# Projection tiles between the heads of attention, and gates kept in DRAM, in a hybrid decoder layer

**Profile.** One profiled execution on the slowest core, in us unless ns is written; L12 is line 12 of the kernel. 1 busy time (PEld: TensorE's weight loads), 2 busy tenths in 40 slices (PEclk: granted clock), 3 DMA queues, 4 the chain that ended last, 5 costly groups with the idle time before them and its releaser, 6 DMA issues.

```text
span 2314.0 us, 27272 instructions
## 1 busy us (share of the span) xinstructions
PE 2157.7 (93%) x9578; PEld 1678.8 (73%) x9578; DVE 1610.0 (70%) x1605; ACT 1269.0 (55%) x1309; POOL 190.0 (8%) x128
## 2 busy tenths in 40 slices
PE   6989998899999999968999999999999999999991
PEld 4778786577777788866777777777777777777771
DVE  5231315665666233457999999999999998999985
ACT  4342323454555432135777777777777776777761
POOL 0000000032022000000001010000010110101002
PEclk9989697799999999979999999999999999999996
DMA  7121200312202424236999999999999999999985
GB/s 228 37 82 37 82 18 1 110 55 73 91 24 87 183 100 170 90 110 243 365 346 365 367 366 347 371 358 363 358 363 366 360 362 354 352 355 368 353 326 191
DMA packets 233465, 530.82 MB, mean 229 GB/s; under 512 B 12135, under 2 KB 23711, under 8 KB 233344
## 3 DMA queue, kind: packets, MB, share of 16 engines
q1 hardware_dynamic: 220784, 485.41, 58.8%
q0 software_dynamic: 6912, 25.17, 2.9%
q10 hardware_dynamic: 5712, 19.47, 2.1%
HBM read 504.21 MB, written 25.79 MB: 229 GB/s over the span
## 4 chain that ended last, share of the span: by engine, by line
PE 45%; issue 20%; DMA 13%; DVE 13%; ACT 7%; POOL 1%; DVEq 0%; ACTq 0%; SPq 0%; POOLq 0%
DMA raw<-in_w_dram 12%; PE bank L502 12%; PE bank L503 11%; PE bank L504 11%; DVE wlo L491 6%; ACT whi L486 4%; PE bank L1211 1%; DVE arena L924 1%; PE bank L1319 1%; PE bank L1346 1%; PE bank L1182 1%; PE bank L1821 1%; PE bank L1247 1%; PE bank L1199 1%; PE bank L1814 1%
## 5 line engine op out<-in xcount | busy, mean ns | idle before, releaser
L491 DVE TENSOR_TENSOR wlo<-raw,whi 128x2048 fp32r<-128x2048 f32 x444 | 1012.8, 2294 | 346.3 <-ACT whi L486 345.6
L486 ACT ACTIVATE whi<-raw 128x2048 fp32r<-128x2048 f32 x444 | 847.6, 1915 | 258.9 <-DMA raw<-in_w_dram 127.1
L502 PE MATMUL bank<-whi,t_hi 128*128 128x512 f32 x1312 | 526.6, 401 | 18.0 <-DVE t_lo L1697 13.4
L504 PE MATMUL bank<-whi,t_lo 128*128 128x512 f32 x1312 | 513.8, 392 | 0.0
L503 PE MATMUL bank<-wlo,t_hi 128*128 128x512 f32 x1312 | 513.6, 391 | 0.0
L502 PEld LDWEIGHTS bank<-whi,t_hi 128*128 128x128 f32 x1312 | 255.3, 195 | 91.5 <-issue 43.1
L504 PEld LDWEIGHTS bank<-whi,t_lo 128*128 128x128 f32 x1312 | 255.4, 195 | 50.6
L503 PEld LDWEIGHTS bank<-wlo,t_hi 128*128 128x128 f32 x1312 | 255.8, 195 | 46.9 <-issue 1.0
L502 PE MATMUL bank<-t_hi,whi 128*128 128x512 f32 x608 | 245.1, 403 | 4.3 <-DVE arena L860 2.0
L503 PE MATMUL bank<-t_lo,whi 128*128 128x512 f32 x608 | 240.9, 396 | 0.0
L504 PE MATMUL bank<-t_hi,wlo 128*128 128x512 f32 x608 | 240.4, 395 | 0.0
(11 more groups left out here) (238 smaller groups left out, 2107.1 us busy)
## 6 DMA issues: line engine op xcount, KB each, us to landing
raw<-in_w_dram SPq DMA_DIRECT2D x384, 1024.0 KB, 7.2
raw<-in_w_in_dram SPq DMA_DIRECT2D x42, 1024.0 KB, 7.0
y_d<-arena ACTq DMA_DIRECT2D x32, 512.0 KB, 7.5
raw<-in_w_branch_ssm_dram SPq DMA_DIRECT2D x8, 1024.0 KB, 7.0
raw<-in_w_in_dram SPq DMA_DIRECT2D x8, 512.0 KB, 5.3
yt_d<-arena SPq DMA_DIRECT2D x16, 256.0 KB, 2.3
arena<-yt_d SPq DMA_DIRECT2D x4, 1024.0 KB, 6.8
raw<-in_w_out_dram SPq DMA_DIRECT2D x4, 1024.0 KB, 5.0
```

The lines of the kernel that those rows point to most:

```text
L486: nc.scalar.activation(whi[:, g.slot], raw[:, g.slot], ACT.Copy).then_inc(hi_done, 1)
L491: nc.vector.tensor_tensor(wlo[:, g.slot], raw[:, g.slot], whi[:, g.slot].bitcast(F32), ALU.subtract).then_inc(lo_done, 1)
L502: nc.tensor.matmul(ps, a_hi, b_hi, start=start, stop=False)
L504: return nc.tensor.matmul(ps, a_lo, b_hi, start=False, stop=stop)
```

**Old kernel.**

| what | value |
|---|---|
| median of 3 runs (lowest, highest) | 2307.15 us (2297.97, 2311.53) |
| profiled execution, its own time | 2315.8 us |
| span of its profile | 2314.0 us |
| PE, PEld, DVE, ACT, POOL busy | 93%, 73%, 70%, 55%, 8% |
| mean granted TensorE clock | 0.95 |
| HBM read, written | 504.21 MB, 25.79 MB |

**Task.**

```python
def hybrid_mixer(h, ...):                       # h: 512 tokens x 1024, float32
    proj = h @ w_in
    q, k, v, z, xbc, dt_raw, gate_logits = split(proj)      # q, k, v: 3 groups x 8 heads x 64; gates: 2 x 1024
    for gi, (window, dilation) in enumerate(((128, 1), (512, 4), (2048, 16))):
        o, l = dilated_window_attention(q[gi], k[gi], v[gi], rel_bias[gi], window, dilation)
    mix_w = softmax(stack(lses), axis=0)                    # over the 3 groups
    attn = sum(mix_w[..., None] * stack(outs), axis=0)
    y_attn = attn @ w_branch_attn                           # 512 -> 1024
    xs, bm, cm = split(silu(causal_depthwise_conv(xbc, conv_w, conv_b)))
    y = ssd_chunked(xs, softplus(dt_raw + dt_bias), -exp(a_log), bm, cm) + d_skip * xs   # 4 groups, chunks of 128
    y = group_rmsnorm(y * silu(z)) * ssm_norm_w
    y_ssm = y @ w_branch_ssm                                # 2048 -> 1024
    gates = sigmoid(gate_logits + gate_bias)
    return (gates[0] * y_attn + gates[1] * y_ssm) @ w_out

x = x + hybrid_mixer(rmsnorm(x, norm_mix), ...)
x = x + moe_ffn(rmsnorm(x, norm_ffn), ...)      # top 4 of 32 experts, clamped SwiGLU
return rmsnorm(x, norm_final)
```

**Patch.** Groups 1 and 2's q, k, v tiles are computed between the heads of the group before (12 tiles each), and the 16 gate tiles between the heads of group 2 (9), after the transposed rows (3) and in the merge (4). There, k and v of group 1 have a buffer of their own, which shares its room with `u_hi` and `u_lo`. Scores stay two heads ahead; a head's values come after its own transposes and a tile. ScalarE writes gate tiles with their bias added, GpSimd stores each to DRAM (16 x 256 KB), and SyncE reads them back in two halves at the end of the state-space part, where ScalarE takes the sigmoid of a half in one instruction. The share rows are spread by one matmul of 128 columns of weights in place of two of 64. The `attn`, `ssm` and `out` panels use other banks, so that `attn` can follow the last chunk.

```diff
+        with nc.sbuf_tensor("u_plain", [P, 8, SEQ], F32) as u_plain:
+            pass
...
+        k_of = [k_t, u_plain[:, 0:4], k_t]
+        v_of = [v_t, u_plain[:, 4:8], v_t]
...
         for g in range(NG):
             panels += [("q", g, 4, 2, "act"), ("k", g, 4, 2, "act"), ("v", g, 4, 2, "act")]
+        panels += [("gate", i, 4, 2, "act") for i in range(4)]
...
-        panels += [("gate", i, 4, 2, "act") for i in range(4)]
...
+        def fill_tiles(g):
+
+            if g < NG - 1:
+                return [(name, g + 1, j) for name in ("q", "k", "v") for j in range(4)]
+            return [("gate", i, j) for i in range(4) for j in range(4)]
+
+        def fill_at(g, h):
+
+            first = 1 + h + (sum(1 for b in PAIRED if b < h) if g < NG - 1 else 0)
+            return [first, first + 1] if g < NG - 1 and h in PAIRED else [first]
+
+        def fill_bank(g, m):
+            return 0 if g == 0 else (0, 3)[m % 2]
```

With `PAIRED = (1, 3, 5)`. SyncE, at the end of the state-space part:

```diff
+            sp.wait_ge(y_chunk, TT * NSG)
+            sp.wait_ge(yt_saved[0], 16 * 2 * (NSG - 1))
+            sp.wait_ge(yt_saved[1], 16 * 2 * (NSG - 1))
+            rows_again(0)
+            sp.wait_ge(gate_saved, 16 * 8)
+            sp.wait_ge(gate_late_saved, 16 * 8)
+            gates_again(0)
+            sp.wait_ge(gsq_done, TT * NSG)
+            rows_again(1)
             spill(NSG - 1)
...
+            rows_again(2)
+            sp.wait_ge(yt_saved[0], 16 * 2 * NSG)
+            sp.wait_ge(yt_saved[1], 16 * 2 * NSG)
+            sp.wait_ge(gate_in, 16)
+            gates_again(1)
+            load_panel(order["ssm", 2])
+            load_panel(order["ssm", 3])
+            sp.wait_ge(yb_lo, 1)
+            rows_again(3)
```

ScalarE (VectorE has the same order, with `split_lo`):

```diff
+            def filled(g, m):
+
+                tile_out(*fill_tiles(g)[m], fill_bank(g, m))
+                granule = next_granule(*fill_tiles(g)[m])
+                if granule:
+                    split_hi(act, granule)
...
                 exponentials(0)
+                filled(g, 0)
                 for h in range(HPG):
                     n = HPG * g + h
-                    if h < HPG - 1:
-                        exponentials(h + 1)
...
+                    if h < HPG - 1:
+                        exponentials(h + 1)
+                    for m in fill_at(g, h):
+                        filled(g, m)
+
...
+            def gates_on(half):
+                act.wait_ge(gate_in, 16 * half + 16)
+                nc.scalar.activation(gates[:, half], gates[:, half], ACT.Sigmoid).then_inc(gate_on, 1)
+
+            ahead(order["ssm", 0])
+            ahead(order["ssm", 1])
             rows_back(0, t_hi[:, 0:4], first_of["attn", 0])
+            for f in range(4):
+                turned(NSG - 1, f)
+            gates_on(0)
             rows_back(1, t_hi[:, 4:8], first_of["attn", 0])
```

TensorE:

```diff
                 scores(0)
                 scores(1)
+                filled(g, 0)
                 for h in range(HPG):
                     turn_probs(h)
-                    if h:
-                        values(h - 1)
+                    at = fill_at(g, h)
+                    filled(g, at[0])
+                    values(h)
                     if h < HPG - 2:
                         scores(h + 2)
-                values(HPG - 1)
-
-
-            pe.wait_ge(u_out, 4 * NG)
+                    for m in at[1:]:
+                        filled(g, m)
+
...
+            for m in range(9, 12):
+                filled(NG - 1, m)
...
-            bc_panel(0)
-            pe.wait_ge(share_ready, 1)
+            pe.wait_ge(share_ready, 2)
             for hp in range(4):
                 for g in range(NG):
                     n = NG * hp + g
                     if n >= 4:
                         pe.wait_ge(share_used, n - 3)
-
-                    for half in range(2):
-                        m = nc.tensor.matmul(bank[64 * half:64 * half + 64, n % 4],
-                                             bc(ident[0:HPG, 2 * hp + half:2 * hp + half + 1], [(0, 64)]),
-                                             e_row[:, g], start=True, stop=True)
-                    m.then_inc(share_psum, 1)
+                    nc.tensor.matmul(bank[:, SHARE_BANK[n % 4]], head_of[:, P * hp:P * hp + P], e_row[:, g], start=True,
+                                     stop=True).then_inc(share_psum, 1)
+                filled(NG - 1, 12 + hp)
+            bc_panel(0)
...
-            for i in range(4):
-                panel("gate", i, from_h,
-                      (lambda j: wait_out(pe, "gate", i - 1, j)) if i else (lambda j: pe.wait_ge(y_chunk, TT * NSG)),
-                      (lambda j: [turned(NSG - 1, f) for f in range(4)] if j == 0 else None) if i == 0 else None)
```

More of the change, by code:

```diff
@@ L213, in build @@
         z_row = merge(SEQ, parts=HPG)
+        head_of = merge(4 * P, parts=HPG)
         ssd = Region(0, ARENA)
@@ L235, in build, with gate_row @@
         sp = [y_turn[0][:, i * 128:(i + 1) * 128].rearrange("p (t h) -> p t h", t=TT) for i in range(4)]
-        gates = Region(4096, 4096 + 8192)(2, KD, SEQ)
-        y_back = [Region(0, 2048)(4, SEQ), Region(2048, 4096)(4, SEQ), Region(12288, 14336)(4, SEQ)]
+        gates = Region(6144, 6144 + 8192)(2, KD, SEQ)
+        y_back = [Region(0, 2048)(4, SEQ), Region(2048, 4096)(4, SEQ), Region(4096, 6144)(4, SEQ)]
+        k_of = [k_t, u_plain[:, 0:4], k_t]
+        v_of = [v_t, u_plain[:, 4:8], v_t]
+        prob_rows = [p.rearrange("p a b -> p (a b)") for p in prob_t]
+        late_rows = [prob_rows[0][:, 512:1024], prob_rows[1][:, 512:1024], prob_rows[0][:, 0:512], prob_rows[1][:, 0:512]]
+        def gate_row(f):
+            return u_plain[:, f] if f < 8 else late_rows[f % 4]
         small = sb("small", [P, 176])
@@ L333, in wait_out, with next_granule @@
             eng.wait_ge(*out_at[key])
+        PAIRED = (1, 3, 5)
+        ROW_BANK = (2, 4, 5, 6, 7, 1)
+        SHARE_BANK = (1, 2, 4, 5)
+        OUT_BANK = (4, 5, 2, 3, 0, 1, 6, 7)
+        def fill_tiles(g):
[7 more added lines that the diff above has]
+            return 0 if g == 0 else (0, 3)[m % 2]
+        def next_granule(name, i, j):
+            ahead = panel_granules(order[name, i] + 1)
+            if (name, i) == ("gate", 3):
+                xs = panel_granules(order["xs", 0])
+                ahead += [xs[0], None, xs[1]]
+            return ahead[j] if j < len(ahead) else None
         def group_tokens(row, g, t=None):
@@ L413, in mixer_loads, with load_bias @@
             sp.wait_ge(bias_saved, 16)
-            for g in range(NG):
+            def load_bias(g):
                 if g:
@@ L420, in mixer_loads @@
                     .then_inc(bias_in, 16)
[L421 to L424, removed]
+            load_bias(0)
+            for i in range(3, 8):
+                load_panel(i)
+            load_bias(1)
+            for i in range(8, 11):
+                load_panel(i)
+            load_bias(2)
+            for i in range(11, order["z", 0]):
+                load_panel(i)
+            i = order["z", 0]
             for g in range(NSG):
@@ L431, in mixer_loads @@
                 for _ in range(3):
-                    if i < order["gate", 0]:
+                    if i < order["attn", 0]:
                         load_panel(i)
@@ L436, in mixer_loads, with rows_again, gates_again @@
                     spill(g - 1)
-            load_panel(order["gate", 0])
-            load_panel(order["gate", 1])
-            spill(NSG - 1)
[L440 to L446, removed]
+            for i in range(order["attn", 0], order["ssm", 2]):
+                load_panel(i)
+            def rows_again(g):
+                sp.dma_start(y_back[g % 3], yt_d[g].rearrange("f p s -> p f s")).then_inc(yb_in[g % 3], 16)
+            def gates_again(half):
+                sp.dma_start(gates[:, half], gate_d[half].rearrange("f p s -> p f s")).then_inc(gate_in, 16)
+            sp.wait_ge(y_chunk, TT * NSG)
[7 more added lines that the diff above has]
+            rows_again(1)
+            spill(NSG - 1)
+            rows_again(2)
[7 more added lines that the diff above has]
+            rows_again(3)
+            for i in range(order["ssm", 4], len(panels)):
                 load_panel(i)
-                if i == order["ssm", 1]:
-                    sp.wait_ge(yb_lo, 1)
-                    sp.dma_start(y_back[0], yt_d[3].rearrange("f p s -> p f s")).then_inc(yb_in[0], 16)
             sp.wait_ge(yb_lo, NSG)
@@ L600, in dt_copies, with tile_out @@
                     .then_inc(dt_out, 1)
-            for g in range(NG):
[L603 to L621, removed]
+            def tile_out(name, i, j, from_bank):
+                wait_tile(act, name, i, j)
+                if name == "q":
+                    nc.scalar.activation(q_t[i][:, j].rearrange("p (t i) -> p t i", t=TT),
+                                         turned_tokens(bank[:, from_bank], i), ACT.Copy,
+                                         scale=HEAD_DIM ** -0.5).then_inc(act_out, 1)
+                elif name == "gate":
+                    f = 4 * i + j
```

(205 more changed lines are left out.)

34 lines of the change are left out of this document (23 added, 11 removed).

**Predicted.** TensorE was taken as the path through attention and merge, neither staying busy nor at full clock. From 2307 us, 72 won and 12 lost to stalls at the mixer's end gave 2247 us, range 2222 to 2275.

**Effect.** The kernel now needs 2.5% less time.

The changed kernel takes 2252.48 us (median of 4 runs, 2243.51 to 2259.16) against 2309.34 us before (4 runs, one more than the three known ahead). The ratio is 0.9746, with a 95% interval of 0.9718 to 0.9774: 57 us less, where 60 were forecast. The profiled execution has a span of 2249.9 us, the one before 2314.0 us.

A forecast was written before the change was run, and what follows sets the result against it.

The forecast's parts named there:

- TensorE's waits and halved clock were what could be won: Attention and merge: small matmuls wait for ScalarE and VectorE and the clock halves, losing 80 us in four stretches.
- one tile a head is enough and weights land in time: Later groups' heads: each has at most 5 us to fill, one tile is about 5.4 us; granules still land in time.
- The size of the gain, 72 us: Attention and merge: 85% of 85 us, the 80 us loss plus 5 us for share matmuls, taken as won.
- Another 5 us for half as many share matmuls: Merge: share matmuls fall from 48 records, 20.7 us at half clock, to 24 at full clock, 5 us beyond the loss.
- 12 us lost at the mixer's end to stalls for y and the gates: Mixer's end: attn panels, 22 us, cover y's read-back but not quite the gates' read-back, sigmoid and multiplications; 12 us with clock.
- the experts' part keeps its time: Expert part of the kernel: its time was to stay unchanged, adding nothing to the sum.

**Why the prediction was right, and where its terms were wrong.**

The forecast was 2247 us, 60 us less; measured were 2252.48 us, 57 us less. The cause was forecast rightly. That the numbers lie so close is partly luck: the gain of the stretch was sized by a discount that covered an error, the 12 us set against it were not lost, and the rest of the kernel, which was to keep its time, took 6.2 us more in the profiles.

**The main cause.** Three quarters of the gain are the tiles standing between the heads of attention. With the tiles moved behind the heads of their group (and the heads' own order as before), and all the rest of the change kept, the stretch from the first scores to the router was 880.4 us against 827.0 us: 53.4 of the 70.2 us that the change takes off it (897.3 us before). In run time, the same kernel had a ratio of 0.9961 to the kernel before, the changed one 0.9746. The other 16.9 us lie in the merge and behind it for the most part, and no run separates their parts.

**That TensorE's waits and halved clock were what could be won: right, and each is half of it.** Of the 53.4 us, 26.2 are idle time and 27.2 the same work at a lower clock. To the kernel with the tiles behind the heads (all of group 0's in one bank), six spare matmuls in each head were added, 33 us whose result nobody reads. The stretch grew by only 3.3 us and the run time by 8.5 us; the clock over group 1's heads rose from 0.66 to 0.96, and 22 us came back by it. The Trainium skill, page "TensorE: Matmul & The Clock Gate", section "What's actually happening", says that the throttled state is the default and activity releases it; the trace agrees, 0.66 to 0.96 by added work alone.

**That one tile a head is enough and weights land in time: right.** In the changed kernel TensorE has no wait left in the three groups' heads, and 58.00 of 58 us busy at clock 1.00 in windows of groups 0 and 1.

**The size of the gain, 72 us: right by a discount, not by its parts.** The prediction added up 80 us in four windows of the kernel before, as the length of a window less busy time times clock, added 5 us for the share matmuls, and took 85% of it without giving a reason. Measured were 70.2 us: 66.5 up to the first transposes of xs, and 3.7 more by the router. The step that was mis-sized is busy time times clock as the work done. It halves every matmul at half clock, and a later head's scores don't halve: they read every fourth key, and eight records took 2.18 us at half clock and 2.06 us at full. With neighbouring keys they took 1.16 us and the stretch was 15.9 us shorter. Of the 16 later heads 8 had their scores at half clock in the kernel before, so by an estimate from these rows 8 x (2.06 - 0.5 x 2.18) = 8 us of the counted loss could not be won. By the prediction's own count the changed kernel still loses 2.8 and 7.0 us in the last two of the four windows. The 13 us taken off stood in for this by chance. The page "SBUF — State Buffer" of the Trainium skill, section "Door 1: The DMA port swizzle", says that an access crossing to a new 16-byte line pays a penalty; four float32 apart each key is on a new line, and 1.16 against 2.06 us agrees with it. The same note lets float32 be read up to 4 apart for free. Exactly 4 apart was not free here, by the same two numbers, and the measurement decides.

**Another 5 us for half as many share matmuls (those that spread the groups' shares over the channels in the merge): wrong.** With them alone put back as 48 records of 64 output channels, twelve took 2.79 us, against 2.84 us for six of 128, and the stretch changed by 0.5 us. The two halves, which go to different output partitions, run at the same time. The prediction counted records, where 48 records of 1056 ns in 20.7 us already told of an overlap. What the share matmuls won they won by the clock: 20.7 us at clock 0.50 before, 12.0 us in all now, with the last three of their four groups at 0.96 to 1.00.

**12 us lost at the mixer's end to stalls for y and the gates: wrong, nothing was lost against the kernel before.** From the end of the last chunk's matmuls to the router TensorE took 251.4 us before, 164.3 without the gate panels' 87.1, and takes 163.8 us now. The stalls exist, but mostly on other engines. VectorE's multiplications by the gates (L1131) waited 11.0 us for the sigmoid (L834), and ScalarE's copy of turned rows of y (L763) waited 6.8 us for a store to land, in the timeline of the changed kernel:

```profile
789.65 1.30 ACT L763 ACTIVATE arena<-bank,cols 128x512 f32<-128x512 f32 x2 [6.75 <-DMA yt_d<-arena]
790.39 0.50 PE L564 MATMUL bank<-u_hi,whi 128*128 128x512 f32 x1 [2.63 <-ACT arena L763]
...
792.27 3.62 ACT L834 ACTIVATE arena<-arena 128x4096 f32<-128x4096 f32 x1
...
795.92 4.87 DVE L1131 TENSOR_TENSOR arena<-arena,bank 128x512 f32<-128x512 f32 x8 [11.04 <-ACT arena L834]
```

TensorE had eight banks for the eight `attn` tiles, and the first quarter of y was split long before `ssm` began at 797.6 us. VectorE's late multiplications freed the first of these banks at about 796.6 us, a microsecond ahead of that, and so cost TensorE nothing. The store did reach it: 2.6 us of wait, the first row of TensorE above, and some 3 us at half clock behind it. None of five variants with the same end shows this wait; they took 466.8 to 467.1 us from the first transposes of xs to the router, the changed kernel 467.7. Its own waits between 745 and 860 us are 4.4 us in all. The kernel before had 3.7 us of waits there and some 6 us at half clock of its own. Pricing a late transfer has to ask which wait of TensorE it ends.

**That the experts' part keeps its time: not settled to 6 us.** Outside the stretch, which is the experts' part and the 106 us ahead of the first scores, the profiles of these two kernels and of five variants took 1416.7 (before), 1417.5, 1420.1, 1420.6, 1421.8, 1422.8 and 1422.9 us (changed). From the router on, with the same number of instructions, it was 1309.8 us before and 1316.6 us changed. Together with runs of one kernel that differ by up to 18 us, this is why the stretch says 70 us and the times 57. What moves that part wasn't tried.

**What to carry to other kernels.**

Where one engine runs short dependent matmuls, large independent ones put between them can pay twice, for the waits and for the clock, as they did here in equal parts; a run with useless matmuls in the gaps tells how much is the clock. Busy time times clock overstates what a faster clock can win wherever an operand is read with a stride: look for a group of the same shape at both levels in the trace. And a transfer made later costs TensorE only from the point where its next free bank or operand depends on it.

**What the runs showed of the hardware that was not expected.**

TensorE can be busy without a gap and still at half clock. In the kernel before, inside group 1's heads:

```profile
240.00:250.00 10.00, 10.00 (x41) 8.18 (x41) 4.09 (x7) 3.99 (x18) 0.00 (x0) 0.50 0.00 0
```

And in the changed kernel's merge the tile that follows the first six share records (8 partitions deep) has its first dozen matmuls at 0.43 us from start to start, the lower level, where 0.23 us is usual. Two of them:

```profile
408.30 0.63 PE L565 MATMUL bank<-t_lo,whi 128*128 128x512 f32 x1
408.73 0.63 PE L566 MATMUL bank<-t_hi,wlo 128*128 128x512 f32 x1
```

What TensorE did before was a wait of 2.78 us and then those six records. The wait isn't needed for it: behind the second and the fourth six, which had none, the spacing goes to 0.43 us again, for about 3 us each (from 418.7 and from 436.0 us). These three stretches are why the merge's window still shows 0.88. Matmuls into the two halves of the output partitions overlap fully (twelve records in 2.79 us, six in 2.84), and reading the moving operand at a stride of four float32 makes a 128-column float32 matmul cost 0.52 us in place of 0.29 us (four in 2.06 and 1.16 us).
